# Four low parts of the second layer's output weights moved from VectorE to GpSimd

## The chip, the cores and the metric

The kernel runs on eight cores of one Trainium2 chip, the same program on each. A core has TensorE (products), VectorE and ScalarE (elementwise work), GpSimd (elementwise work and DMA issues) and SyncE (here it issues the weights' DMAs). Each core computes 128 of the 1024 tokens, with the tokens before it that these depend on. The metric is the device time of the slowest core in microseconds, as the median over runs.

## The reference

An encoder trunk of two layers with d_model 1024, in float32. The first layer mixes by retention, the second by sliding-window attention with 16 query heads, 2 key-value heads, sinks and a relative bias. Each is followed by layer norms, a squared-ReLU MLP (4096 wide) and a gated input embedding. What matters here is the end of the second layer's attention:

```
probs = jax.nn.softmax(jnp.concatenate([logits, sink], axis=-1), axis=-1)[..., :-1]
o = jnp.einsum('bnkgij,bnjkd->bnikgd', probs.astype(vb.dtype), vb).reshape(B, S, D_MODEL)
return o @ w_out
```

`w_out` has 1024x1024 elements.

## The kernel before

**Split weights.** Weights stream from HBM in chunks of 128x1024 float32 (512 KB, `CHUNKS`), and most are split into two parts of which TensorE takes products in its replicated-float32 type: the high part `wh` is `raw` rounded by a copy on ScalarE (L1164), the low part `wl` is `raw - wh`, a subtraction on VectorE (L1533). A product then takes three matmuls: high by high, high by low, low by high (`w_form`, L725, L728, L729).

**Order.** All queues are written out by hand. SyncE issues every chunk's DMA in the order of `CHUNKS` (L533), each once the buffer's last user is through: `released` waits for the count of low parts, `raw_lo`, in that order. ScalarE makes the high parts in the same order (`split`), and counts them in `raw_hi`; VectorE makes the low parts (its own `split`) and counts them in `raw_lo`. Both put the calls of `split` between their other work by hand. TensorE's `chunk` waits for the chunk's count of `raw_lo`, and when it is through with a pair of `wh` and `wl`, it counts `w_used`, for which ScalarE's next high part in that slot waits. There are nine such slots.

**The stretch of the change.** The output weights of the second layer's attention are eight chunks, `("swa_o", 0)` to `("swa_o", 7)`, here chunks 0 to 7. Heads are worked in four groups g of four (two for each key-value head and pair of rows). For a group: TensorE makes the logits (L993); VectorE adds the bias (L1959), adds the halo mask (L1964), takes the row maxima (L1966), combines them with the sinks (L1967, L1969, 128x4 elements; `maxima`); ScalarE takes the exponentials (L1405, `exps`); VectorE scales them by the reciprocal sums (L1974, L1975, L1977; `scaled_probs`); TensorE transposes them (L737), ScalarE copies (L1415), TensorE multiplies with the values (L1010, `heads`); ScalarE and VectorE take the high and low part of the result (L1421 and L1984, `heads_lo`); and `swa_out(g)` takes the products with chunks 2g and 2g + 1. VectorE's order before is:

```python
scaled_probs(1)
split(first_out)
queries_out(1)
split(first_out + 1)
maxima(2)
heads_lo(0)
maxima(3)
scaled_probs(2)
split(first_out + 2)
heads_lo(1)
scaled_probs(3)
split(AHEAD[first_out + 1])
```

The last of these makes chunks 3 to 6. GpSimd's last work is the issue of four DMAs early in the first layer's output products (L623). Behind the attention come the layer norm, the MLP in eight steps of eight chunks each, and the last norm and gate. The MLP's chunks reuse the raw buffers of chunks 0 to 7.

Of the kernel before, what the change touches and what calls it, by code (L numbers as in the profile page):

```python
# [22 lines left out]
F32 = mybir.dt.float32  # L23
F32R = mybir.dt.float32r
ACT = mybir.ActivationFunctionType
ALU = mybir.AluOpType
# [59 lines left out]
def direct(chunk):  # L86

    return chunk[0] in ("w_o", "ple_w0", "gate0", "swa_kv") or (chunk[0] == "up0" and chunk[1] < FIRST)


def chunk_plan():

    plan = [("w_k", 0), ("x_feat", 0), ("w_k", 1)] + [("x_feat", k) for k in range(1, KT)]
    plan += [("w_" + name, i) for name, i in KEYS_AND_QUERIES[2:]]
    plan += [("w_g", m) for m in range(RET_HEADS * DV_T)]
    for pair in range(PAIRS):
        plan += [("x_tok", t) for t in range(KT)]
        if pair == 0:
            plan += [("w_v", m) for m in range(2 * DV_T)]
    plan += [("w_v", 2 * DV_T + m) for m in range(2 * DV_T)]  # L100
    outs = [("w_o", 2 * m + c) for c in range(2) for m in range(FIRST_O)] + [("w_o", c) for c in range(2 * FIRST_O, 2 * KT)]
    early = W_SLOTS + 3
    for i, chunk in enumerate(outs):
        plan.append(chunk)
        n = i - (2 * KT - 1 - 2 * (early - 1))
        if n >= 0 and n % 2 == 0:
            plan.append(("up0", FIRST + n // 2))
    plan += [("up0", m) for m in range(FIRST)]
    plan += [("ple_w0", c) for c in range(2)]
    plan += [("up0", m) for m in range(FIRST + early, FF_T)]  # L110
    plan += [("down0", c) for c in range(4 * KT)]
    plan += [("ple_w1", c) for c in range(2)]
    plan += [("gate0", m) for m in range(KT)]
    plan += [("swa_kv", c) for c in range(2)]
    plan += [("swa_q", c) for c in range(2 * KT // 2)]
    plan += [("swa_o", c) for c in range(2 * KT // 2)]
    for j in range(UPS + 1):
        if j < UPS:
            plan += [("up1", 4 * j + c) for c in range(4)]
        if j > 0:  # L120
            plan += [("down1", 4 * (j - 1) + c) for c in (LAST_DOWN if j == UPS else range(4))]
    plan += [("gate1", c) for c in range(2 * KT // 2)]
    return plan
# [47 lines left out]
CHUNKS = chunk_plan()  # L171
IN_STREAM = [n for n, c in enumerate(CHUNKS) if c[0] != "x_feat" and not direct(c)]
# [2 lines left out]

DIRECT_STREAM = [n for n, c in enumerate(CHUNKS) if direct(c)]
SPLITS_UPTO = list(itertools.accumulate(not direct(c) for c in CHUNKS))
DIRECT_UPTO = list(itertools.accumulate(direct(c) for c in CHUNKS))
NTH = {c: n for n, c in enumerate(WEIGHTS)}

# [53 lines left out]
def slot_plan(count, slots, more, leave={}, gates={}):  # L234

    free, plan = [(s, None) for s in range(slots)], []
    for n in range(count):
        new = more.get(n, 0)
        free = [(slots + s, gates.get(n)) for s in range(new)] + free
        slots += new  # L240
        s, before = free.pop(0)
        plan.append((s, before))
        if n < leave.get(s, count):
            free.append((s, n))
    return plan


def ahead_plan(plan):

    upto, n = [], 0  # L250
    for c in range(len(plan)):
        while n < len(plan) and (plan[n][1] is None or plan[n][1] < c):
# [15 lines left out]
W_PLACE = slot_plan(len(WEIGHTS), W_SLOTS, dict.fromkeys(W_SINCE, 1), dict.fromkeys(W_BORROWED, V_LAST - W_SLOTS - 2),  # L268
                    dict(zip(W_SINCE, W_GATES)))
# [8 lines left out]
RAW_PLACE = slot_plan(len(CHUNKS), RAW_SLOTS,  # L278
                      {OUT_SINCE: RAW_OUT, LATE_SINCE: RAW_LATE, PARTS_SINCE: len(RAW_PARTS), RAW_SINCE: RAW_MORE},
                      dict.fromkeys(OUT_SLOTS, CHUNKS.index(("w_o", 2 * KT - 1)) - RAW_SLOTS - RAW_OUT)  # L280
                      | dict.fromkeys(LATE_SLOTS, CHUNKS.index(("up0", 3 * FIRST)))
                      | dict.fromkeys(PARTS_SLOTS, PARTS_UNTIL))
# [3 lines left out]
PART_LAST = {j: max(n for n, (s, _) in enumerate(RAW_PLACE) if s == slot) for j, slot in zip(RAW_PARTS, PARTS_SLOTS)}  # L286
# [8 lines left out]
def build(nc, given, out):  # L295
    ctx = ExitStack()
    with ctx:
# [7 lines left out]
        def fixed(name, shape, dt=F32):  # L305
            offset = edge[0]
            edge[0] += (4 * int(np.prod(shape[1:])) + 31) // 32 * 32
            return at(name, offset, shape, dt)
# [8 lines left out]
        wh = [fixed(f"wh{i}", [P, CHW], F32R) for i in range(W_SLOTS)]  # L317
        wl = [fixed(f"wl{i}", [P, CHW], F32R) for i in range(W_SLOTS)]
        raw = [fixed(f"raw{i}", [P, CHW]) for i in range(RAW_SLOTS)]
# [102 lines left out]
        def sem(name):  # L422
            return ctx.enter_context(nc.semaphore(name))
# [8 lines left out]
        turns_in, const_in, rows_in, rows_out, late_in, y_out = (  # L432
            sem(n) for n in ("turns_in", "const_in", "rows_in", "rows_out", "late_in", "y_out"))
        const_set, rows_set = sem("const_set"), sem("rows_set")
        raw_hi, raw_lo, w_used, direct_used = sem("raw_hi"), sem("raw_lo"), sem("w_used"), sem("direct_used")
        win_hi, win_lo = sem("win_hi"), sem("win_lo")
        lo_out, dve = sem("lo_out"), sem("dve")
# [28 lines left out]
        def full(engine, job):  # L466
            b, before = PLACE[job]
            engine.wait_ge(bank_full[b], before + 1)
            return b
# [6 lines left out]
        def released(engine, n):  # L476

            if direct(CHUNKS[n]):
                engine.wait_ge(direct_used, DIRECT_UPTO[n])
            else:  # L480
                engine.wait_ge(raw_lo, SPLITS_UPTO[n])

        def head_sums(h):

# [62 lines left out]
        def _(pool):  # L547
# [74 lines left out]
            for i in range(4):  # L622
                pool.dma_start(ln1[:, i, :], given["ln1"][i:i + 1, :].broadcast_to((P, D))).then_inc(late_in, 16)  # L623


        @block.tensor
        def _(pe):
# [11 lines left out]
            def chunk():  # L639

                n = started[0]
                started[0] += 1

                if n == 0:

                    pe.wait_ge(first_lo, 1)
                else:
                    pe.wait_ge(raw_lo, SPLITS_UPTO[IN_STREAM[n]])
                return W_PLACE[n][0]

            taken, owed = [0], [0]
# [457 lines left out]
            for i, part in enumerate(GATES[1:]):  # L1109
                b, n = bank(("gate1", 1 + i)), part.stop - part.start  # L1110
# [17 lines left out]
        def _(act):  # L1128
            done = [2, 1]
# [38 lines left out]
            def ahead(job):  # L1168
                split(AHEAD[last_chunk(job)])
# [295 lines left out]
            for j in range(UPS + 1):  # L1465
                if j > 0:
                    if j < UPS:
                        split(NTH["up1", 4 * j + 3])
                    b = full(act, ("h_turn", j - 1))
                    if j - 1 in RAW_PARTS:  # L1470

                        act.wait_ge(raw_lo, SPLITS_UPTO[PART_LAST[j - 1]])
                    act.activation(h1[:, 4 * (j - 1):4 * j, 0, :], ps[:, b, :].rearrange("p (a s) -> p a s", a=4),
                                   ACT.Copy).then_inc(ht_hi, 1)
                if j < UPS:
                    job = ("up1", j)

                    if j == 0:
                        split(NTH["up1", 5])
                    elif j == UPS - 1:  # L1480
                        split(NTH["down1", 4 * j - 2])
                    else:
                        ahead(job)
                    b = full(act, job)
                    if j >= 2:

                        act.wait_ge(hsq_done, j - 1)
                    act.activation(relu1[:, j % 2, :], ps[:, b, :], ACT.Relu).then_inc(relu_done, 1)
                    if j == 0:

                        act.mul(acc[:], acc[:], ALPHA).then_inc(rescaled, 1)
                if j == UPS - 1:

                    split(NTH["down1", 4 * j - 1])
                elif 0 < j < UPS:
                    split(AHEAD[NTH["down1", 4 * j - 1]])
# [13 lines left out]
        def _(dv):  # L1510
            done, step = [2, 1], [0]
# [7 lines left out]
            def split(upto):  # L1519

                while done[1] <= min(upto, len(WEIGHTS) - 1):
                    n, w = done
                    if direct(CHUNKS[n]):
                        done[0] += 1
                        continue
                    src = raw[RAW_PLACE[n][0]][:]
                    dv.wait_ge(raw_hi, SPLITS_UPTO[n])
                    if CHUNKS[n][0] == "x_feat":
                        hi, lo = xs[:, 0, CHUNKS[n][1], :], xs[:, 1, CHUNKS[n][1], :]
                    else:  # L1530
                        hi, lo = (a[W_PLACE[w][0]][:] for a in (wh, wl))
                        done[1] += 1
                    dv.tensor_tensor(lo, src, hi.bitcast(F32), ALU.subtract).then_inc(raw_lo, 1)  # L1533
                    done[0] += 1
# [688 lines left out]
```

## Time and profile before

| what | us |
|---|---|
| median of 3 runs | 680.98 (679.87 to 685.23) |
| profiled execution | 683.16 |
| its span, slowest core (7) | 681.4 |
| spans of the eight cores | 674.9 to 681.4 |
| TensorE busy | 654.3 (96%) |
| VectorE busy | 469.8 (69%) |
| ScalarE busy | 342.6 (50%) |
| GpSimd busy | 60.7 (9%) |
| subtractions L1533 on VectorE, raw to wl | 144.9 in 117, mean 1.248 |

The busy time of TensorE includes time in which it runs at a lower clock. Its clock is given as the share of full speed that was granted. A view of waits names what released an engine; a chain of waits goes back from the last instruction to what released each step. Times within the span are those of core 7 unless a line names another.

### The profile page before, as it was taken

How to read it: one execution, taken by the hardware profiler on the slowest of the kernel's cores; microseconds unless marked ns; L12 is line 12 of the kernel's file. 1: busy time of each engine (PE TensorE's matmuls, PEld its weight loads, DVE VectorE, ACT ScalarE, POOL GpSimd, SP SyncE). 2: the span in 40 equal slices, each digit the busy share in tenths (PEclk: the TensorE clock that was granted, in tenths of full speed). 3: DMA queues.
4: the chain of work that ended last, by engine and by line, in shares of the span. 5: the costliest groups of instructions: out<-in, count | busy, mean ns of one | idle time of the engine just before them, and what ended most of it. 6: DMA issues, size and time to landing. Idle time of an engine off the chain costs nothing.

```text
span 681.4 us, 10258 instructions; the slowest of 8 cores (674.9 to 681.4 us)
## 1 busy us (share of the span) xinstructions
PE 654.3 (96%) x3868; PEld 602.1 (88%) x3868; DVE 469.8 (69%) x710; ACT 342.6 (50%) x540; POOL 60.7 (9%) x76
## 2 busy tenths in 40 slices
PE   3999999999999999999899999999998889999997
PEld 2888888999999999999899999999997666888876
DVE  4564443687627796645568887666466888989897
ACT  4422221266524654314257665555255668687764
POOL 0064463400001000000200000000000000000000
PEclk9999999999999999999999999999999999999999
DMA  7944437178823855569974777887667996999980
GB/s 225 282 151 129 120 101 136 58 224 236 227 92 92 245 160 188 193 189 297 296 231 149 211 240 220 243 231 227 188 235 206 331 319 176 274 305 338 317 296 34
DMA packets 40497, 143.21 MB, mean 210 GB/s; under 512 B 4800, under 2 KB 5616, under 8 KB 40448
## 3 DMA queue, kind: packets, MB, share of 16 engines
q1 hardware_dynamic: 38160, 135.55, 64.7%
q0 software_dynamic: 2288, 7.00, 4.5%
q8 instruction: 31, 0.51, 0.3%
q14 instruction: 18, 0.15, 0.1%
HBM read 141.22 MB, written 1.31 MB: 209 GB/s over the span
## 4 chain that ended last, share of the span: by engine, by line
PE 80%; DMA 7%; DVE 6%; ACT 3%; issue 2%; POOL 1%; SPq 0%; DVEq 0%; ACTq 0%
PE ps L708 22%; PE ps L712 10%; PE ps L683 8%; PE ps L790 4%; PE ps L794 4%; PE ps L795 4%; DMA raw<-in_down 4%; PE ps L725 4%; PE ps L729 3%; PE ps L728 3%; PE ps L833 3%; PE ps L837 3%; PE ps L836 3%; DVE wl L1533 3%; DMA raw<-in_up 2%
## 5 line engine op out<-in xcount | busy, mean ns | idle before, releaser
L1533 DVE TENSOR_TENSOR wl<-raw,wh 128x1024 fp32r<-128x1024 f32 x117 | 144.9, 1248 | 37.0 <-ACT wh L1164 36.1
L1164 ACT ACTIVATE wh<-raw 128x1024 fp32r<-128x1024 f32 x117 | 122.8, 1055 | 94.0 <-PE ps L708 70.1
L708 PE MATMUL ps<-xw,wh 128*128 128x384 f32 x376 | 108.0, 360 | 1.3 <-DVE wl L1533 1.3
L712 PE MATMUL ps<-xw,wl 128*128 128x192 f32 x376 | 94.2, 250 | 0.0
L708 PEld LDWEIGHTS ps<-xw,wh 128*128 128x128 f32 x376 | 70.6, 188 | 1.7 <-issue 1.5
L712 PEld LDWEIGHTS ps<-xw,wl 128*128 128x128 f32 x376 | 71.8, 191 | 0.2
L790 PE MATMUL ps<-xs,wh 128*128 128x512 f32 x128 | 52.4, 409 | 10.6 <-DVE xs L1554 10.1
L708 PE MATMUL ps<-h,wh 128*128 128x384 f32 x216 | 62.4, 361 | 0.0
L712 PE MATMUL ps<-h,wl 128*128 128x192 f32 x216 | 54.5, 252 | 0.0
L794 PE MATMUL ps<-xs,wh 128*128 128x512 f32 x128 | 51.8, 405 | 0.0
L795 PE MATMUL ps<-xs,wl 128*128 128x512 f32 x128 | 51.7, 404 | 0.0
L712 PEld LDWEIGHTS ps<-h,wl 128*128 128x128 f32 x216 | 41.3, 191 | 0.0
L708 PEld LDWEIGHTS ps<-h,wh 128*128 128x128 f32 x216 | 40.5, 188 | 0.0
L790 PEld LDWEIGHTS ps<-xs,wh 128*128 128x128 f32 x128 | 24.9, 194 | 17.2 <-issue 10.4
L795 PEld LDWEIGHTS ps<-xs,wl 128*128 128x128 f32 x128 | 24.9, 195 | 6.0
L794 PEld LDWEIGHTS ps<-xs,wh 128*128 128x128 f32 x128 | 25.0, 195 | 5.6
L725 PE MATMUL ps<-wh,xt 128*128 128x512 f32 x62 | 25.9, 418 | 1.8 <-DVE wl L1533 1.3
L1533 DVE TENSOR_TENSOR wl<-raw_window,wh 128x1024 fp32r<-128x1024 f32 x19 | 22.6, 1220 | 3.2 <-ACT wh L1164 2.9
L1178 ACT ACTIVATE lo_half<-ps 128x192 f32<-128x192 f32 x40 | 13.0, 326 | 23.5 <-PE ps L712 23.5
L729 PE MATMUL ps<-wh,xt 128*128 128x512 f32 x62 | 24.5, 395 | 0.0
L728 PE MATMUL ps<-wl,xt 128*128 128x512 f32 x62 | 24.4, 393 | 0.0
L833 PE MATMUL ps<-dec,wh 128*128 128x384 f32 x72 | 24.1, 335 | 0.0
(346 smaller groups left out, 1525.8 us busy)
## 6 DMA issues: line engine op xcount, KB each, us to landing
raw<-in_down SPq DMA_DIRECT2D x41, 512.0 KB, 4.9
raw<-in_up SPq DMA_DIRECT2D x35, 512.0 KB, 7.2
raw<-in_w_g SPq DMA_DIRECT2D x16, 512.0 KB, 4.7
raw<-in_x_tok SPq DMA_DIRECT2D x16, 512.0 KB, 5.0
raw<-in_w_v SPq DMA_DIRECT2D x16, 512.0 KB, 4.3
raw_window<-in_up SPq DMA_DIRECT2D x9, 512.0 KB, 5.9
raw_window<-in_down SPq DMA_DIRECT2D x9, 512.0 KB, 12.1
raw<-in_w_q SPq DMA_DIRECT2D x8, 512.0 KB, 6.7
```

The lines of the kernel that those rows point to most:

```text
L683: mm = pe.matmul(ps[:, b, 0:columns], w[:, k % KT * P:(k % KT + 1) * P], right(k), start=k == 0, stop=end)
L708: first = pe.matmul(ps[:, b, 0:2 * WIN], wh[s][:, w], x, start=k == 0, stop=False)
L712: mm = pe.matmul(ps[:, b, WIN:2 * WIN], wl[s][:, w], x[:, 0], start=False, stop=k == chunks * KT - 1)
L725: first = pe.matmul(ps[:, b, :], xh_, w_hi, start=begin and c == a == 0, stop=False)
L728: release(pe.matmul(ps[:, b, :], xh_, w_lo, start=False, stop=False))
L729: mm = pe.matmul(ps[:, b, :], xl_, w_hi, start=False, stop=end and c == chunks - 1 and a == 1)
L790: first = pe.matmul(ps[:, b, :], wh[s][:, w], xs[:, 0, k, cut], start=k == 0, stop=False)
L794: pe.matmul(ps[:, b, :], wh[s][:, w], xs[:, 1, k, cut], start=False, stop=False)
L795: mm = pe.matmul(ps[:, b, :], wl[s][:, w], xs[:, 0, k, cut], start=False, stop=k == KT - 1)
L833: first = pe.matmul(to, wh[s][:, w], hi, start=j == 0, stop=False)
L1164: act.activation(wh[slot][:], raw[r][:], ACT.Copy).then_inc(raw_hi, 1)
L1533: dv.tensor_tensor(lo, src, hi.bitcast(F32), ALU.subtract).then_inc(raw_lo, 1)
```

## The change

GpSimd makes the low parts of chunks 0 to 3, at the end of its queue, each once ScalarE's high part is there, and counts them in a semaphore of its own, `pool_lo`. VectorE's `split` passes over them. Whoever waited for `raw_lo` now asks `low_part`, which waits for `pool_lo` for these four and otherwise for `raw_lo` with a count that leaves them out (`LOWS_UPTO`). SyncE, TensorE and ScalarE (L1472) are such waiters. Buffers, slots, chunk order and the arithmetic stay as they are.

```diff
--- before.py
+++ after.py
@@ -175,6 +175,8 @@
 
 DIRECT_STREAM = [n for n, c in enumerate(CHUNKS) if direct(c)]
 SPLITS_UPTO = list(itertools.accumulate(not direct(c) for c in CHUNKS))
+POOL_LOW = [CHUNKS.index(c) for c in (("swa_o", 0), ("swa_o", 1), ("swa_o", 2), ("swa_o", 3))]
+LOWS_UPTO = list(itertools.accumulate(not direct(c) and n not in POOL_LOW for n, c in enumerate(CHUNKS)))
 DIRECT_UPTO = list(itertools.accumulate(direct(c) for c in CHUNKS))
 NTH = {c: n for n, c in enumerate(WEIGHTS)}
 
@@ -432,6 +434,7 @@
         turns_in, const_in, rows_in, rows_out, late_in, y_out = (
             sem(n) for n in ("turns_in", "const_in", "rows_in", "rows_out", "late_in", "y_out"))
         const_set, rows_set = sem("const_set"), sem("rows_set")
+        pool_lo = sem("pool_lo")
         raw_hi, raw_lo, w_used, direct_used = sem("raw_hi"), sem("raw_lo"), sem("w_used"), sem("direct_used")
         win_hi, win_lo = sem("win_hi"), sem("win_lo")
         lo_out, dve = sem("lo_out"), sem("dve")
@@ -478,7 +481,14 @@
             if direct(CHUNKS[n]):
                 engine.wait_ge(direct_used, DIRECT_UPTO[n])
             else:
-                engine.wait_ge(raw_lo, SPLITS_UPTO[n])
+                low_part(engine, n)
+
+        def low_part(engine, n):
+
+            if n in POOL_LOW:
+                engine.wait_ge(pool_lo, POOL_LOW.index(n) + 1)
+            else:
+                engine.wait_ge(raw_lo, LOWS_UPTO[n])
 
         def head_sums(h):
 
@@ -622,6 +632,12 @@
             for i in range(4):
                 pool.dma_start(ln1[:, i, :], given["ln1"][i:i + 1, :].broadcast_to((P, D))).then_inc(late_in, 16)
 
+            for n in POOL_LOW:
+                slot = W_PLACE[IN_STREAM.index(n)][0]
+                pool.wait_ge(raw_hi, SPLITS_UPTO[n])
+                pool.tensor_tensor(wl[slot][:], raw[RAW_PLACE[n][0]][:], wh[slot][:].bitcast(F32),
+                                   ALU.subtract).then_inc(pool_lo, 1)
+
 
         @block.tensor
         def _(pe):
@@ -645,7 +661,7 @@
 
                     pe.wait_ge(first_lo, 1)
                 else:
-                    pe.wait_ge(raw_lo, SPLITS_UPTO[IN_STREAM[n]])
+                    low_part(pe, IN_STREAM[n])
                 return W_PLACE[n][0]
 
             taken, owed = [0], [0]
@@ -1469,7 +1485,7 @@
                     b = full(act, ("h_turn", j - 1))
                     if j - 1 in RAW_PARTS:
 
-                        act.wait_ge(raw_lo, SPLITS_UPTO[PART_LAST[j - 1]])
+                        low_part(act, PART_LAST[j - 1])
                     act.activation(h1[:, 4 * (j - 1):4 * j, 0, :], ps[:, b, :].rearrange("p (a s) -> p a s", a=4),
                                    ACT.Copy).then_inc(ht_hi, 1)
                 if j < UPS:
@@ -1522,6 +1538,10 @@
                     n, w = done
                     if direct(CHUNKS[n]):
                         done[0] += 1
+                        continue
+                    if n in POOL_LOW:
+                        done[0] += 1
+                        done[1] += 1
                         continue
                     src = raw[RAW_PLACE[n][0]][:]
                     dv.wait_ge(raw_hi, SPLITS_UPTO[n])
```

On VectorE, where the second attention's groups 1 to 3 are worked (`per_row` holds the row maxima and sums, `prob` the logits and probabilities, `ot` the heads, `wl` low parts), the order before was:

```order
513 L1533 TENSOR_TENSOR wl4_113<-raw_window2_66,wh4_112 128x1024
514 L1938 TENSOR_SCALAR qw_127<-ps 128x256 x2
515 L1533 TENSOR_TENSOR wl5_73<-raw_queries_108,wh5_72 128x1024
516 L1959 TENSOR_TENSOR prob_129<-ps,bias_143 128x256 x2
517 L1964 TENSOR_SCALAR prob_129<-prob_129,halo_98 128x2x64
518 L1966 TENSOR_REDUCE per_row_101<-prob_129 128x4
519 L1967 SCALAR_TENSOR_TENSOR per_row_101<-per_row_101,neg_sink_100 128x4
520 L1969 TENSOR_TENSOR per_row_101<-per_row_101,sink_99 128x4
521 L1984 TENSOR_TENSOR ot_135<-ps,ot_135 128x2x128
```

and is now, for the same stretch (lines are 20 further on):

```order
513 L1958 TENSOR_SCALAR qw_127<-ps 128x256 x2
514 L1979 TENSOR_TENSOR prob_129<-ps,bias_143 128x256 x2
515 L1984 TENSOR_SCALAR prob_129<-prob_129,halo_98 128x2x64
516 L1986 TENSOR_REDUCE per_row_101<-prob_129 128x4
517 L1987 SCALAR_TENSOR_TENSOR per_row_101<-per_row_101,neg_sink_100 128x4
518 L1989 TENSOR_TENSOR per_row_101<-per_row_101,sink_99 128x4
519 L2004 TENSOR_TENSOR ot_135<-ps,ot_135 128x2x128
```

The low parts of chunks 0 and 1 are gone from between the scaling of the queries and the logits; nothing else has moved. The end of the same stretch on VectorE, before:

```order
529 L1977 TENSOR_TENSOR prob_129<-prob_129,per_row_101 128x512
530 L1533 TENSOR_TENSOR wl1_53<-raw_far0_161,wh1_50 128x1024
531 L1984 TENSOR_TENSOR ot_135<-ps,ot_135 128x2x128
532 L1974 TENSOR_TENSOR per_row_101<-per_row_101 128x4
533 L1975 RECIPROCAL per_row_101<-per_row_101 128x4
534 L1977 TENSOR_TENSOR prob_129<-prob_129,per_row_101 128x512
535 L1533 TENSOR_TENSOR wl2_54<-raw_far1_162,wh2_51 128x1024
536 L1533 TENSOR_TENSOR wl0_52<-raw_part6_159,wh0_49 128x1024
```

Rows 530 and 535, the low parts of chunks 2 and 3, leave it, so that chunk 4 (row 536) follows the scaling of group 3 directly. On GpSimd the end of the queue is now:

```order
72 L631 DMA bias_143<-bias_rows 64x8x128
73 L633 DMA ln1_144<-in_ln1 128x1024 x4
74 L638 TENSOR_TENSOR wl4_113<-raw_window2_66,wh4_112 128x1024 [waits raw_hi]
75 L638 TENSOR_TENSOR wl5_73<-raw_queries_108,wh5_72 128x1024 [waits raw_hi]
76 L638 TENSOR_TENSOR wl1_53<-raw_far0_161,wh1_50 128x1024 [waits raw_hi]
77 L638 TENSOR_TENSOR wl2_54<-raw_far1_162,wh2_51 128x1024 [waits raw_hi]
```

The four rows 74 to 77 are new, and wait for high parts alone; the DMA issues of rows 72 and 73 were its last work before.

## Rows read from the trace of the kernel before

**Rows 1.** Chain of waits: start us, length us, engine, tile, line, instructions.
```profile
528.98 0.43 PE ps L725
...
537.72 0.65 PE ps L993 x7
...
538.39 0.77 DVE prob L1959 x2
...
547.23 1.15 DVE wl L1533
...
548.42 0.50 PE ps L725
```
**Rows 2.** Timeline of VectorE: start us, length us, line, operation, [idle before, releaser].
```profile
537.11 1.23 DVE L1533 TENSOR_TENSOR wl<-raw_queries,wh 128x1024 fp32r<-128x1024 f32 x1 [0.48 <-ACT wh L1164]
...
540.30 0.17 DVE L1967 SCALAR_TENSOR_TENSOR per_row<-per_row,neg_sink 128x4 f32<-128x4 f32 x1
...
545.56 0.42 DVE L1984 TENSOR_TENSOR ot<-ps,ot 128x256 fp32r<-128x256 f32 x1
...
546.54 0.69 DVE L1977 TENSOR_TENSOR prob<-prob,per_row 128x512 f32<-128x512 f32 x1
```
**Rows 3.** Timeline of ScalarE: high parts of chunks 1 to 3 and of heads.
```profile
536.02 1.06 ACT L1164 ACTIVATE wh<-raw_queries 128x1024 fp32r<-128x1024 f32 x1 [0.18 <-ACT pt L1415]
...
537.25 1.05 ACT L1164 ACTIVATE wh<-raw_far 128x1024 fp32r<-128x1024 f32 x1
...
545.17 0.36 ACT L1421 ACTIVATE ot<-ps 128x256 fp32r<-128x256 f32 x1
545.43 1.05 ACT L1164 ACTIVATE wh<-raw_far 128x1024 fp32r<-128x1024 f32 x1
```
**Rows 4.** Timeline of TensorE, first product with the output weights, and heads.
```profile
541.06 0.50 PE L725 MATMUL ps<-wh,ot 128*128 128x512 f32 x1 [1.56 <-DVE ot L1984]
...
544.05 0.69 PE L1010 MATMUL ps<-pt,vn 128*64 128x64 f32 x16
```
**Rows 5.** Timeline of GpSimd in the keys' stage.
```profile
99.43 2.29 POOL L572 TENSOR_TENSOR kr<-kr,rot 128x512 f32<-128x512 f32 x1
101.67 1.30 POOL L573 TENSOR_TENSOR kr<-kr,rot 128x512 f32<-128x512 f32 x1
...
105.03 0.60 POOL L582 TENSOR_TENSOR zbuf<-summed,sinb 128x192 f32<-128x192 f32 x1
```
**Rows 6.** Timeline of VectorE beside them.
```profile
100.47 0.35 DVE L1544 TENSOR_TENSOR summed<-ps,lo_half 128x192 f32<-128x192 f32 x1
...
101.74 2.32 DVE L1533 TENSOR_TENSOR wl<-raw,wh 128x1024 fp32r<-128x1024 f32 x1 [0.66 <-ACT wh L1164]
```
**Rows 7.** Timeline of TensorE, first logits, behind its longest gap in this attention.
```profile
525.92 1.48 PE L993 MATMUL ps<-kt,qw 64*128 64x128 f32 x16 [1.97 <-DVE qw L1938]
```
**Rows 8.** Windows, core 7: stretch, its us, TensorE busy, granted clock, DMA share, GB/s.
```profile
527.00:528.00 1.00, 1.00 (x5) 0.50 0.82 299
```
**Rows 9.** Windows of all cores, same columns: core 0 (two rows), then core 7.
```profile
520.00:531.00 11.00, 8.22 (x53) 1.00 0.99 293
538.00:545.00 7.00, 5.64 (x38) 1.00 0.99 363
...
520.00:531.00 11.00, 9.03 (x51) 0.84 0.97 274
```
**Rows 10.** Windows, core 7: us, busy PE, PEld, DVE, ACT, POOL, clock, DMA share, GB/s.
```profile
540.00:548.00 8.00, 5.93 (x38) 4.18 (x38) 7.22 (x19) 6.54 (x23) 0.00 (x0) 1.00 0.99 329
...
560.00:568.00 8.00, 7.01 (x33) 4.74 (x32) 7.27 (x14) 5.40 (x8) 0.00 (x0) 1.00 0.48 176
...
604.00:660.00 56.00, 54.97 (x255) 44.51 (x254) 50.29 (x49) 40.20 (x45) 0.00 (x0) 1.00 0.99 328
```
**Rows 11.** Timeline of SyncE's DMA issues.
```profile
545.65 3.07 SPq L533 DMA_DIRECT2D raw_far<-in_down  x2
```
**Rows 12.** Waits of TensorE, 570 to 664 us: total us, times, longest.
```profile
PE ps L725 <- DVE wl L1533: 0.9, 2, 0.6
```

## The prediction

> **What bounds the kernel now.** I began with the page: TensorE is busy for 96% of the span, so time is lost only where it waits or runs at a lower clock. I then read the chain of waits in the stretch that the change touches, the four output-weight chunks 0 to 3 of the second layer's attention (536 to 557 us). There the chain leaves TensorE. From 538.39 it runs through VectorE's work on the logits of query groups 2 and 3 and then the low part of chunk 3 (547.23 for 1.15 us), which releases the product at 548.42 [rows 1]. The reader is to see that this stretch hangs on latency: VectorE, ScalarE and TensorE hand small pieces to each other, and TensorE waits 1.56 us before the first product with the output weights [rows 4]. The last view is the tail. DMA idles about half of 560 to 568 us and is busy for 0.99 of 604 to 660 [rows 10], yet TensorE is busy for 54.97 of those 56 us. So work that comes later at 550 comes later at the end.
>
> **What is taken off VectorE: nothing is gained.** Four subtractions of 1.22 to 1.23 us leave it, and each must have stood in the way to be worth anything.
> - Chunk 0 stands ahead of the scaling of the queries, which waits for TensorE and ScalarE anyway. It is worth nothing.
> - Chunk 1 runs from 537.11 to 538.34 [rows 2], and the logits' first operation starts at 538.39, released by TensorE's products [rows 1]. If I mistrust that releaser, taking the subtraction away brings at most about 0.3 us; I take 0.
> - Chunk 2 stands ahead of the low part of head group 1. That one needs ScalarE's high part, which runs from 545.17 for 0.36 us [rows 3], so it can't start before 545.53, and it starts at 545.56 [rows 2]. Worth 0.
> - Chunk 3 is on the chain with 1.15 us. It isn't saved but moved, see below.
>
> **What GpSimd pays for one subtraction.** The trace has no 128x1024 operation on GpSimd. Undisturbed, 512 columns take 1.30 us and 192 take 0.60 [rows 5], or 2.19 ns for each further column: 1.30 + 512 x 0.00219 = 2.4 us. Bounds from the same rows: not under 1.30 (half the work), not over 2 x 2.29 = 4.6 (two halves, each held up as the worst row is). I take 2.4, since the two clean rows set it and the longer rows have a cause of their own, the next point.
>
> The Trainium skill's GPSIMD Engine Reference (section Performance versus the Vector engine) has 4497 ns for a two-input operation of 2048 columns; half of that would be an estimate of 2.25 us, and the sum would come out some 0.4 us lower.
>
> **The two engines hold each other up.** In the keys' stage a GpSimd operation of 512 columns that meets a subtraction of VectorE takes 2.29 instead of 1.30 us (99.43), and the subtraction that starts at 101.74, 0.07 us after a GpSimd operation, takes 2.32 instead of 1.22 us: it ran only when the other had ended at 102.97 [rows 5, 6]. One waits for the whole of the other. Operations of VectorE with one input in PSUM aren't stretched: the one at 100.47 takes its 0.35 us in the middle of GpSimd's [rows 6]. The open question is whether VectorE's four-element operations on the softmax's row maxima, which read two SBUF inputs (L1967, 0.17 us at 540.30), wait as well. No row shows it. Below, that is 0; above, it is the whole of a GpSimd operation. I take the wait, because their operands lie as those of the subtraction do.
>
> The Trainium skill's SBUF — State Buffer (section Who interferes with whom) states this rule, that a VectorE instruction with two SBUF inputs and a GpSimd instruction that reads SBUF exclude each other for a whole instruction. By that rule size doesn't matter and the term is paid in full; the long operations of the trace agree (2.32 against 1.22 us).
>
> **First delay, before chunks 0 and 1 are used: 1.6 us.** ScalarE's high part of chunk 1 ends at 536.02 + 1.06 = 537.08, that of chunk 2 at 537.25 + 1.05 = 538.30 [rows 3]. GpSimd takes chunk 1 from about 537.2 to 539.6, and straight after it chunk 2, to 542.0. At 540.30 VectorE comes to L1967 [rows 2] and waits until 542.0 instead, less 0.1 for what is already under way. Behind it in VectorE's queue stand the low part of head group 0, for which TensorE waits, and the maxima of group 3, for which ScalarE's exponentials and through them everything to chunk 3 wait. So +1.6 us: TensorE's first product with the output weights goes from 541.06 to about 542.7.
>
> **Second delay, the clock: 1.0 us.** TensorE's gap before that product grows from 1.56 to some 3.2 us. After the kernel's other gap, of 1.97 us ahead of 525.92 [rows 7], the granted clock of core 7 stands at 0.50 in 527 to 528 [rows 8], which is 1.2 of 2.4 GHz. Over 520 to 531 six of the eight cores show a fall, with a mean as core 7's (0.84), and cores 0 and 5 show 1.00. Over 538 to 545, with the gap of 1.56, all eight show 1.00 [rows 9]. With 3.2 us I expect the fall on most cores. A step between products is then 0.43 us [rows 1], at full clock half of that, and the low clock lasted some 3 us: 7 x 0.2 = 1.4 us. Group 1's heads end on TensorE at 544.05 + 0.69 = 544.74 and ScalarE takes them at 545.17 [rows 3, 4], so 0.4 of it is hidden; 1.0 stays.
>
> **Third delay, chunk 3: 1.2 us.** Its high part ends at 545.43 + 1.05 = 546.48 [rows 3]. GpSimd could start at 546.6, but VectorE begins the scaling of group 3 (L1977, two SBUF inputs) at 546.54, for 0.69 us [rows 2]. GpSimd gets in at 547.2 and ends at 549.6, where VectorE ended at about 548.4. Had GpSimd gone first it would end at 549.0, a delay of 0.6 (below); the upper end is the full 2.4 with nothing in its way earlier. I take 1.2, since VectorE is 0.1 us ahead. What is late next: chunk 4's subtraction on VectorE, which now follows chunk 3's at once, waits to 549.6 too, and behind it stand chunks 5 and 6 and the low part of group 2, all 1.2 us later. The transposes on TensorE reach that low part by their own path, 1.2 us late as well. They tie, so this is counted once.
>
> **SyncE and the rest.** The waits for a free raw buffer follow the low parts in order. Chunk 0's and 1's come 1 us later; chunk 2's comes at 542 instead of 545.6, and the transfer issued at 545.65 [rows 11] goes some 3 us earlier, into queues that are full (0.99 busy from 540 to 548 [rows 10]). The total of bytes in flight doesn't grow, because the buffers behind it are freed by later chunks. Taken as 0.
>
> **Sum.** 1.6 + 1.0 + 1.2 = 3.8 us. The profiled execution took 683.16 us (span 681.4), 2.2 over the median of 680.98: it becomes 687.0, and the median 680.98 + 3.8 = **684.8 us**. The tail can take back at most about 0.9 us, which is what TensorE waits there for low parts [rows 12].
>
> **Rivals.**
> - *No fall of the clock*: for it, cores 0 and 5 kept it after 1.97 us. 1.6 + 1.2 = 2.8, 683.8 us. Chance 0.15.
> - *The four-element operations don't wait*: then the first two delays vanish and the third alone is left, 1.2 us (0.6 if GpSimd goes first): 681.6 to 682.2 us. Against it, the two inputs in SBUF. Chance 0.17.
> - *Covered*: the earlier transfer and the tail's waits take back most of it, 680.5 to 681.5 us. Against it, TensorE is busy in 98% of the tail. Chance 0.08.
> - *Faster*: GpSimd's operation takes only the lower bound of 1.30 us. Then chunk 2 ends by 539.8, ahead of L1967, chunk 3 ends at 547.9 (-0.5), and the earlier transfer saves one chunk's time in the DMA-bound tail, 524 KB / 328 GB/s = 1.6 us. 678.9 us. It decides below about 1.5 us for an operation; two clean rows speak against it. Chance 0.05.
> - *Slower by over 1%*: GpSimd's operation costs x us instead of 2.4. Two operations stand before L1967 or just behind it and one before chunk 3's product, so the sum is 3.8 + 3(x - 2.4); it passes 6.8 at x = 3.4, and at the upper bound of 4.6 it gives 10.4, 691 us. A second fall of the clock in the gap before chunk 3's product, which grows by 1.2 us, would add up to 1.4. Chance 0.10.
>
> The forecast as summed keeps 0.45. Over 1% is 6.8 us (1% is about what a measurement of this kernel can tell from no change). Faster by that: 0.01; within: 0.88; slower: 0.11. The range leaves out the faster rival, most of the covered one and the one over 1%: 681.2 to 687.2.
>
> **What would show it.** On the changed kernel's page GpSimd has four more operations, each of about 2.4 us (the mean may be 2.6 with its waits). In VectorE's timeline the first four-element operation after the third group's maximum shows some 1.8 us instead of 0.17, and the idle time of TensorE before its first output-weight product is near 3.2 us. The windows of 1 us behind that gap show a granted clock of 0.5 on most cores. The product with chunk 3 waits for GpSimd. I am wrong if the four-element operation keeps 0.17 us, if the clock stays at 1.00, or if the delay seen at the end of this stretch is not found at the end of the kernel.

## The result

| | before | after |
|---|---|---|
| median, us | 680.87 (679.27 to 772.29, 42 runs) | 685.3 (682.91 to 775.43, 42 runs) |
| ratio | | 1.0054, 95% interval 1.004 to 1.0069 |
| profiled execution, us | 683.16 | 684.71 |
| its span, slowest core | 681.4 | 682.9 |

The ratio is formed without the runs in which a whole die ran at a low clock; these make up the long ends of the ranges. By it the change costs 0.0054 x 680.87 = 3.7 us (2.7 to 4.7 by the interval). The forecast was 3.8 and 684.8 us, and 687.0 us for the profiled execution, which took 684.71.

The two profiled spans alone, 681.4 and 682.9 us, give no price: in the profile before, core 7 came to the first logits at 525.92 us, where the seven others were there at 520.50 to 524.15, and it took 1.0 us more than they did at the end. So stretches are compared below, core by core.

The page of the changed kernel, whose columns are those of the table before:

```profile
span 682.9 us, 10258 instructions; the slowest of 8 cores (678.3 to 682.9 us)
PE 656.5 (96%) x3868; PEld 604.6 (89%) x3868; DVE 467.2 (68%) x706; ACT 341.5 (50%) x540; POOL 70.8 (10%) x80
```

VectorE has four operations fewer and is busy only 2.6 us less, although the four took 4.9: something stretches others (the two pages are of different cores, 7 and 5). GpSimd's timeline on the slowest core, core 5:

```profile
531.92 2.56 POOL L638 TENSOR_TENSOR wl<-raw_window,wh 128x1024 fp32r<-128x1024 f32 x1 [199.28 <-ACT wh L1180]
535.09 2.37 POOL L638 TENSOR_TENSOR wl<-raw_queries,wh 128x1024 fp32r<-128x1024 f32 x1 [0.61 <-ACT wh L1180]
537.40 2.35 POOL L638 TENSOR_TENSOR wl<-raw_far,wh 128x1024 fp32r<-128x1024 f32 x1
548.01 2.90 POOL L638 TENSOR_TENSOR wl<-raw_far,wh 128x1024 fp32r<-128x1024 f32 x1 [8.26 <-ACT wh L1180]
```

The two that nothing holds up take 2.37 and 2.35 us; the first and the last begin while VectorE scales probabilities and contain that wait. VectorE's timeline beside them:

```profile
537.19 0.35 DVE L1984 TENSOR_SCALAR prob<-prob,halo 128x128 f32<-128x128 f32 x1
537.57 0.69 DVE L1986 TENSOR_REDUCE per_row<-prob 128x4 f32<-128x512 f32 x1
538.29 1.48 DVE L1987 SCALAR_TENSOR_TENSOR per_row<-per_row,neg_sink 128x4 f32<-128x4 f32 x1
...
548.00 0.69 DVE L1997 TENSOR_TENSOR prob<-prob,per_row 128x512 f32<-128x512 f32 x1
549.69 2.31 DVE L1553 TENSOR_TENSOR wl<-raw_part,wh 128x1024 fp32r<-128x1024 f32 x1 [0.99 <-ACT wh L1180]
```

The row at 538.29 is that of 540.30 in [rows 2]: 1.48 us for four elements, which end when GpSimd's chunk 2 does (537.40 + 2.35 = 539.75). All eight cores show 1.48 there. The row at 549.69 is chunk 4, held up until GpSimd's chunk 3 ends at 550.91. The maximum (L1986) takes 0.69 us in the middle of GpSimd's work, as it does without it. The mask operation (L1984) takes 0.35 us; in VectorE's timeline of the kernel before it is this row:

```profile
539.26 0.29 DVE L1964 TENSOR_SCALAR prob<-prob,halo 128x128 f32<-128x128 f32 x1
```

TensorE's timeline answers to [rows 4]:

```profile
540.37 0.79 PE L741 MATMUL ps<-wh,ot 128*128 128x512 f32 x1 [2.94 <-DVE ot L2004]
...
550.97 0.50 PE L741 MATMUL ps<-wh,ot 128*128 128x512 f32 x1 [1.80 <-POOL wl L638]
```

The gap of 1.56 us is 2.94, and the wait before chunk 3's product is 1.80 and released by GpSimd. The granted clock in windows of all cores, with the columns of [rows 9], here core 0, core 4 and core 7:

```profile
535.00:546.00 11.00, 7.71 (x42) 0.84 0.85 286
546.00:556.00 10.00, 8.09 (x57) 0.83 0.62 162
...
535.00:546.00 11.00, 6.54 (x43) 1.00 0.84 292
546.00:556.00 10.00, 8.71 (x58) 0.83 0.71 214
...
535.00:546.00 11.00, 7.20 (x54) 1.00 0.99 353
546.00:556.00 10.00, 8.00 (x62) 1.00 0.67 180
```

Core 0's clock fell behind both gaps, core 4's behind the second alone, core 7's behind neither. To price this I took three points from each core's timeline: the start of the first logits, the first output-weight product and the identity products ahead of the norm (557.78 on core 7 before), and the end of its span.

| us | before, 8 cores | after: no fall (core 7) | first gap only (1, 2, 6) | second only (4) | two falls, or one long (0, 3 and 5) |
|---|---|---|---|---|---|
| first logits to first output-weight product | 14.66 to 15.15 | 16.51 | 16.05 to 16.51 | 16.52 | 16.50 to 16.53 |
| from there to the identity products | 16.72 to 16.77 | 17.81 | 18.97 to 19.04 | 19.36 | 19.95 to 19.97 |
| from there to the end | 122.52 to 122.67, once 123.62 | 122.58 | 122.59 to 122.61 | 122.60 | 122.56 to 122.91 |

The spread of 0.45 us in the first row, before as after, is a fall behind the gap of 1.97 us ahead of the first logits, which some cores have and others don't. Cores 0 and 3 have two falls, core 5 one long one (0.69 over 535 to 546). The middle row is 19.26 us in the mean of the eight cores, 1.4 over core 7's. The last row says that nothing of what is lost is given back later.

### The profile page after: what moved, and what is told of

The parts are those of the page before. It is cut to its first block, busy times and chain, and to the rows that moved or that the text cites. A ratio compares the mean times of both kernels' runs of the same rounds, so it can differ in the third digit from the quotient of the medians.

```text
span 682.9 us, 10258 instructions; the slowest of 8 cores (678.3 to 682.9 us)
## 1 busy us (share of the span) xinstructions
PE 656.5 (96%) x3868; PEld 604.6 (89%) x3868; DVE 467.2 (68%) x706; ACT 341.5 (50%) x540; POOL 70.8 (10%) x80
## 3 DMA queue, kind: packets, MB, share of 16 engines
HBM read 141.22 MB, written 1.31 MB: 209 GB/s over the span
## 4 chain that ended last, share of the span: by engine, by line
PE 89%; DVE 3%; issue 2%; DMA 2%; ACT 2%; POOL 1%; POOLq 0%; SPq 0%; ACTq 0%; DVEq 0%
PE ps L724 22%; PE ps L699 11%; PE ps L728 10%; PE ps L741 5%; PE ps L745 5%; PE ps L744 5%; PE ps L806 5%; PE ps L811 4%; PE ps L810 4%; PE ps L849 3%; PE ps L852 3%; PE ps L853 3%; PE ps L833 2%; DVE wl L1553 1%; DMA raw<-in_x_feat 1%
## 5 line engine op out<-in xcount | busy, mean ns | idle before, releaser
L724 PE MATMUL ps<-xw,wh 128*128 128x384 f32 x376 | 110.2, 365 | 2.0 <-DVE wl L1553 2.0
L806 PE MATMUL ps<-xs,wh 128*128 128x512 f32 x128 | 51.7, 404 | 10.3 <-DVE xs L1574 10.3
L810 PE MATMUL ps<-xs,wh 128*128 128x512 f32 x128 | 51.0, 398 | 0.0
L853 PE MATMUL ps<-dec,wl 128*128 128x384 f32 x72 | 23.8, 331 | 0.0
```

Source lines behind the costliest of these rows:

```text
L724: first = pe.matmul(ps[:, b, 0:2 * WIN], wh[s][:, w], x, start=k == 0, stop=False)
L806: first = pe.matmul(ps[:, b, :], wh[s][:, w], xs[:, 0, k, cut], start=k == 0, stop=False)
L810: pe.matmul(ps[:, b, :], wh[s][:, w], xs[:, 1, k, cut], start=False, stop=False)
```

## Experiments

The theory: the first delay is a collision of VectorE's four-element operation with GpSimd's chunk 2, the second is the clock behind the longer gaps, the third is chunk 3's late low part. The rivals were that chunk 3 alone, or the collision alone, makes the loss, that GpSimd's slowness does wherever it stands, and that the clock's falls are hidden. The kernels with chunk 3, with 0 to 2, with 0 and 1 and with chunk 2 later were measured together on one chip (set 1), the last three below (fills over the maxima, chunk 3 early, the same with the fillings) together on another (set 3), the others before them on that one (set 2). Beside the ratios I give the mean over all cores' spans in the runs that the ratio uses, less that of the kernel before in the same set, since the time of the slowest core alone scatters more. By the scatter of the runs these differences are good to 0.3 to 0.6 us either way.

**One chunk on GpSimd: chunk 3.**

```diff
-POOL_LOW = [... ("swa_o", 0), ("swa_o", 1), ("swa_o", 2), ("swa_o", 3) ...]
+POOL_LOW = [... ("swa_o", 3), ...]
```

> GpSimd makes the low part of chunk 3 alone; chunks 0 to 2 are VectorE's as before. Theory (three delays: a four-element operation of VectorE waits for GpSimd's chunk 2, 1.4 us; TensorE's clock falls after the longer gap, 1.2 us; chunk 3 comes late, 1.1 us): only the third is left. First output-weight product behind a gap of 1.56 us as before, TensorE waits 1.8 us for GpSimd before chunk 3's product, from the first output-weight product to the identity products 17.8 us on a core whose clock holds (16.7 before). Time +1.1 us, up to +2.6 if the clock falls after the gap of 1.8 us on the slowest core: ratio 1.0016 to 1.004. Rival (chunk 3 is no matter, the collision at chunk 2 and the clock make all of it): ratio 1.000.

Ratio 1.004 (1.0025 to 1.0056), mean span +1.95 us. TensorE's timeline and windows of core 3:

```profile
546.52 0.50 PE L741 MATMUL ps<-wh,ot 128*128 128x512 f32 x1 [1.80 <-POOL wl L638]
```

```profile
548.00:549.00 1.00, 1.00 (x4) 0.50 0.79 319
549.00:550.00 1.00, 1.00 (x9) 0.50 1.01 270
```

The gap before the first output-weight product is 1.55 to 1.56 us and the stretch behind it 17.86 us on cores 0 and 4, whose clock holds: +1.1 us is the pure third delay. On the other six the clock falls behind the gap of 1.8 us, and they need 18.96 to 19.33. The rival that chunk 3 is no matter falls. What the theory had only as its upper bound is here the common case: the second gap costs the clock too.

**Three chunks: 0, 1 and 2.** The same line, without `("swa_o", 3)`.

> GpSimd makes chunks 0 to 2, chunk 3 stays on VectorE. Theory: first and second delay are left. The four-element operation of group 2 takes 1.48 us, the gap before the first output-weight product is 2.94 us, the clock falls behind it on about six of eight cores, and the chunk-3 product waits for VectorE 0.7 us as before. Time +1.4 to +2.6 us: ratio 1.002 to 1.004. Rival (chunk 3 alone makes the loss): ratio 1.000, gap 1.56 us.

Ratio 1.0041 (1.0028 to 1.0054), mean span +2.11 us. VectorE's timeline of core 0, then TensorE's:

```profile
534.52 1.48 DVE L1987 SCALAR_TENSOR_TENSOR per_row<-per_row,neg_sink 128x4 f32<-128x4 f32 x1
```

```profile
536.59 0.58 PE L741 MATMUL ps<-wh,ot 128*128 128x512 f32 x1 [2.93 <-DVE ot L2004]
```

The collision and the gap are those of the changed kernel; the stretch behind the gap is 16.73 us on core 1, whose clock holds, and 17.76 to 17.93 on the seven others. A fall there costs 1.0 to 1.2 us. The two parts together give 1.0081 by the ratios, above the 1.0054 of the whole and inside the interval of its 1.007 in set 2. By the mean spans they give 1.95 + 2.11 = 4.1 us, as the whole does there (4.10). So the parts add up as far as this can be measured. Whether a fall behind the first gap makes one behind the second rarer is not shown: behind the second it fell on six of the 13 cores that had fallen behind the first, in two profiles of the changed kernel, and on two of the three others.

**Two chunks: 0 and 1.** The same line with these two.

> GpSimd makes chunks 0 and 1 only. Theory: GpSimd's chunk 1 ends ahead of the four-element operation and nothing follows it, so no delay at all: that operation takes 0.17 us, the gap is 1.55 to 1.6 us, the clock holds behind it. Time within 0.3 us of before: ratio 0.9995 to 1.0005. Rival (any 128x1024 subtraction on GpSimd in this stretch costs, by contention or by its later release of raw buffers to the DMAs): +0.5 us or more, ratio above 1.0007.

Ratio 1.0013 (1.000 to 1.0026), mean span +0.31 us. The four-element operation takes 0.16 us and the gap is 1.61 to 1.62, 0.06 longer than before, because the mask operation ahead of it, which meets the end of GpSimd's chunk 1, takes 0.34 to 0.35 instead of 0.29 us. Of the 0.31 us that is a small part; the clock fell behind this gap on cores 3 and 4, which need 17.9 us for the next stretch, and in none of the eight cores of the profile before. That the clock would hold was expected and missed. The ratio lies above the 1.0005 of the theory, and its interval takes in theory and rival; the timeline shows no cost of GpSimd's operations beyond the 0.06 us and the two falls, whose 1.15 us on two of eight cores are 0.3 us in the mean.

**Chunk 2 later.** All four chunks, and:

```diff
+                if CHUNKS[n] == ("swa_o", 2):
+                    pool.wait_ge(max_done, 3)
                 pool.wait_ge(raw_hi, SPLITS_UPTO[n])
```

> The changed kernel with one more wait: GpSimd begins chunk 2 only when VectorE has finished the maxima of group 2. The same four subtractions on the same engine. Theory: the first delay goes (the operation of group 2 takes 0.17 us) and with it the second; the gap is 1.6 us again; chunk 2's subtraction ends before the maxima of group 3 reach their own four-element operation, or holds it up by under 0.2 us. The third delay stays: +1.1 to +1.3 us against the kernel before (to +2.6 where the clock falls after the gap before chunk 3), ratio 1.0016 to 1.004, and 1 to 2.5 us faster than the changed kernel. Rival (the price is GpSimd's slowness itself, not the collision): as slow as the changed kernel, ratio 1.0054, or slower, since chunk 2 comes later.

Ratio 1.0033 (1.0012 to 1.0053), mean span +2.40 us. The first delay is gone: 0.16 us for the operation, a gap of 1.62. But the next mask operation is held up by chunk 2's subtraction. GpSimd and VectorE on core 0:

```profile
537.80 2.40 POOL L640 TENSOR_TENSOR wl<-raw_far,wh 128x1024 fp32r<-128x1024 f32 x1 [1.28 <-DVE per_row L1991]
539.14 1.15 DVE L1986 TENSOR_SCALAR prob<-prob,halo 128x128 f32<-128x128 f32 x1
```

It reads one tensor, and I had counted two-input operations alone. That is 0.86 us: cores 3 and 7, without a fall, need 18.72 and 18.68 us, which is 16.7 + 1.1 + 0.9. The expectation of 1.1 to 1.3 without a fall was missed for this reason; they paid 2.0. The ratio alone lies in the expected range. The clock fell right behind the first gap on four cores (1, 2, 4 and 5).

**TensorE kept busy in both gaps of the changed kernel.**

```diff
             turn_probs(1)
+            keep_busy(("p_turn", 2), 11, idt)
             swa_out(0)
...
                 for c in range(2):
+                    if (g, c) == (1, 1):
+                        keep_busy(("p_turn", 3), 6, idt)
```

> The changed kernel with 11 identity products on TensorE in the gap before the first output-weight product (2.94 us) and 6 in the gap before chunk 3's product (1.8 us), into banks that are free then; they take 0.24 us each and end before what TensorE waits for. Theory (the changed kernel pays 1.4 us by collision, 1.1 us by chunk 3 and the rest by falls of the clock behind these two gaps): the clock holds behind both, and 2.5 us against the kernel before are left, ratio 1.0035 to 1.004; 1 to 2 us faster than the changed kernel of this call. From the first output-weight product to the identity products of the norm 17.8 us on every core. Rival (the clock's falls cost nothing, since the time lies elsewhere): as slow as the changed kernel, ratio 1.0054, and still over 18.5 us in that stretch.

Ratio 1.0054 (1.0032 to 1.0075), mean span +2.72 us, median 682.11. The first gap's fillings and the product behind them, on core 0, then the windows of all cores for core 0:

```profile
534.18 2.62 PE L763 MATMUL ps<-idt 128*128 128x128 f32 x22
537.29 0.50 PE L741 MATMUL ps<-wh,ot 128*128 128x512 f32 x1 [0.49 <-DVE ot L2007]
```

```profile
535.00:546.00 11.00, 9.29 (x68) 1.00 0.84 294
546.00:556.00 10.00, 9.65 (x74) 1.00 0.88 243
```

All eight cores hold 1.00 there and need 17.83 to 17.87 us from the first output-weight product on. The price without the clock is thus 2.5 us by the timeline, 2.7 by the spans. The ratio missed: 1.0054 where I expected 1.0035 to 1.004, and it is the number of the rival. What speaks against the rival is its other sign, over 18.5 us in that stretch, and the comparison with the changed kernel beside it, next.

**The changed kernel again, in the same set.**

> The changed kernel as it is, on the chip of this call, as the measure for the two others. Theory: ratio 1.0054 within its interval, gap 2.94 us, clock falls behind it on most cores. Rival: another chip shows no falls, and a ratio of 1.0036.

Ratio 1.007 (1.0052 to 1.0088), mean span +4.10 us, median 683.88. All eight cores show 18.97 to 20.39 us in that stretch, where the filled kernel had 17.83 to 17.87. The difference of the two mean spans, 4.10 - 2.72 = 1.4 us (0.7 to 2.1 by the scatter of the runs), is what the falls cost. The intervals of the ratios overlap, so this rests on the mean spans and on the timelines; the stretch alone gives 1.8 us in the mean of the eight cores here and 1.4 in the first profile of the changed kernel.

**The kernel before, kept busy in its two gaps.** 7 identity products before `logits(0)`, 5 before `swa_out(0)`.

> The kernel before with 7 identity products in the gap of 1.97 us before the first logits and 5 in the gap of 1.56 us before the first output-weight product. In the kernel before, the clock falls behind the first of these gaps on about half the cores, which costs them 0.45 us up to the first output-weight product. Theory (falls behind gaps are paid): that 0.45 us goes, the mean granted clock is 0.999 or more on every core, ratio 0.9985 to 0.9995. Rival (a fall is hidden where others are waited for): ratio 0.9997 to 1.0003.

Ratio 1.0011 (0.9996 to 1.0026), mean span -0.16 us. The stretch from the first logits on takes 14.63 to 14.70 us on all cores, so the 0.45 us of those that fell did go. The time doesn't show it, and the expected ratio of 0.9985 to 0.9995 was missed. In the mean over eight cores, of which six fell in the profile before, some 0.3 us was to be gained, and the -0.16 us can be parted neither from that nor from 0.

**Fills in place of chunk 2's subtraction.**

```diff
-                pool.tensor_tensor(wl[slot][:], raw..., wh..., ALU.subtract)
...
+                    for part in range(4):
+                        done = pool.memset(wl[slot][:, part * 256:(part + 1) * 256].bitcast(F32), 0.0)
```

> The changed kernel with GpSimd's subtraction of chunk 2 replaced by four fills of 256 columns of the same tile (the low part of chunk 2 is left out of the result): work that writes SBUF and reads none. Theory (two inputs of VectorE from SBUF against an SBUF read of GpSimd): VectorE's four-element operation of group 2 takes its 0.17 us though GpSimd is busy, and the gap before the first output-weight product is 1.6 us. Rival (any GpSimd operation under way holds it up): it waits for the end of the fill that runs then. A fill is perhaps a quarter of 1 us, so the wait would be a few tenths at most if they are short; the fills have to be seen to overlap it for the run to decide.

One run, 682.97 us. GpSimd's timeline on core 0, then VectorE's:

```profile
532.45 2.37 POOL L643 TENSOR_TENSOR wl<-raw_queries,wh 128x1024 fp32r<-128x1024 f32 x1 [0.38 <-ACT wh L1185]
534.75 1.07 POOL L640 MEMSET wl<- 128x256 f32 x4
```

```profile
534.55 1.35 DVE L1989 TENSOR_SCALAR prob<-prob,halo 128x128 f32<-128x128 f32 x1
...
536.66 0.16 DVE L1992 SCALAR_TENSOR_TENSOR per_row<-per_row,neg_sink 128x4 f32<-128x4 f32 x1
```

The fills ended at 535.82, before the four-element operation, so they didn't test it. They held up the mask operation instead, for 1.06 us on all eight cores, and the gap before the first output-weight product was 2.62 us where I expected 1.6.

**Fills over the maxima.** The same, with 16 fills of 64 columns, begun when the mask operation is done.

> The changed kernel with GpSimd's subtraction of chunk 2 replaced by 16 fills of 64 columns of the same tile (its low part is left out of the result), begun when VectorE has finished adding the mask in group 2, so that they run while VectorE takes the maxima and comes to its four-element operation 0.7 us later. Theory (two SBUF inputs on VectorE are held up by GpSimd's reads of SBUF alone): that operation takes 0.17 us with fills before and behind it. Rival (any GpSimd work on SBUF holds it up): it waits for the end of the fills, 1 us or more, as VectorE's one-input mask operation waited 1.06 us for four fills.

One run, 680.66 us. Core 0, GpSimd and VectorE:

```profile
534.00 1.45 POOL L644 MEMSET wl<- 128x64 f32 x16 [0.20 <-DVE prob L1993]
```

```profile
534.63 0.16 DVE L1997 SCALAR_TENSOR_TENSOR per_row<-per_row,neg_sink 128x4 f32<-128x4 f32 x1
534.83 0.16 DVE L1999 TENSOR_TENSOR per_row<-per_row,sink 128x4 f32<-128x4 f32 x1
```

Both two-input operations run in the midst of the fills. A GpSimd subtraction held the first of them up, fills didn't: it takes 0.16 us on all eight cores. The fills are short, 0.09 us each, so the end of a single one would have been a wait of under 0.1 us, and none is seen. The longer fills of the run before (0.27 us each) did hold up the one-input mask operation. Both kernels were run once.

**Chunk 3 early.** GpSimd makes chunks 0, 1 and 3:

```diff
+                if CHUNKS[n] == ("swa_o", 3):
+                    pool.wait_ge(max_done, 3)
...
-            split(first_out + 2)
+            split(first_out + 3)
             exps(2)
             turned_probs(1)
             exps(3)
             heads_hi(1)
-            split(first_out + 3)
```

> GpSimd makes chunks 0, 1 and 3, VectorE makes chunk 2 as before. ScalarE makes chunk 3's high part right after chunk 2's, where it waits for 2.4 us before, and GpSimd begins chunk 3 when VectorE has finished the maxima of group 2. Theory (what costs is where GpSimd's operation falls: on VectorE's two-input operations, or behind a late high part): neither happens, the chunk-3 product doesn't wait, and 0.7 us of TensorE's wait before it goes: from the first output-weight product to the identity products of the norm 16.0 us (16.7 before). Time against the kernel before -0.6 us, plus the few falls of the clock that a gap of 1.62 us brought in the run with chunks 0 and 1: ratio 0.999 to 1.0005, and 2 to 4 us faster than the changed kernel. Rival (GpSimd's part costs wherever it stands): ratio over 1.0015.

Ratio 1.001 (0.9991 to 1.0029), mean span +0.36 us. GpSimd's and VectorE's timelines of core 0:

```profile
536.34 2.38 POOL L640 TENSOR_TENSOR wl<-raw_far,wh 128x1024 fp32r<-128x1024 f32 x1 [1.27 <-DVE per_row L1990]
```

```profile
537.68 1.13 DVE L1985 TENSOR_SCALAR prob<-prob,halo 128x128 f32<-128x128 f32 x1
```

Chunk 3's product no longer waits, but the mask operation of group 3, held up for 0.84 us, gives the 0.7 us back: 16.60 to 16.66 us on five cores where I expected 16.0 (16.7 before), and 17.21 to 17.28 on the three whose clock fell behind the gap of 1.62 us (0, 5 and 6). The ratio lies just above the expected 0.999 to 1.0005, and its interval reaches past the rival's 1.0015. With three of the four subtractions on GpSimd the kernel loses some 0.4 us instead of 4, so slowness as such is not the main cause. The edit moves ScalarE's work as well, though: what it brings covers the collision.

**The same with the fillings.**

> The kernel of the run before this one with 7 identity products in the gap before the first logits and 5 in the gap before the first output-weight product. Theory: no fall of the clock is left behind these gaps, granted clock 0.999 to 1.000 on every core, 16.0 us from the first output-weight product to the norm's identity products, and the stretch from the first logits to that product 14.7 us on every core. Ratio 0.998 to 0.9995. Rival (the slowest core is set elsewhere): ratio 1.000 to 1.0015, as with the fillings in the kernel before.

Ratio 1.0014 (0.9999 to 1.0029), mean span -0.05 us; 16.58 to 16.64 us (16.0 expected) and 14.71 to 14.75 us on the eight cores. The clock held on all of them, but the expected ratio of 0.998 to 0.9995 was missed and lies where the rival had it. No version measured faster than the kernel before.

## Why the prediction was right, and where its terms were off

- **Nothing gained on VectorE**: right. With chunks 0 and 1 on GpSimd, TensorE's first output-weight product came no earlier (14.71 to 14.74 us behind the first logits where the clock held, 14.66 to 14.67 before).
- **GpSimd's operation, 2.4 us**: 2.35 to 2.37 measured (2.40 at most in the experiments), so the slope from 192 and 512 columns held. The Trainium skill's GPSIMD Engine Reference (section Performance versus the Vector engine) has 4497 ns for 2048 columns; the estimate of half of it, 2.25 us, was a little short.
- **First delay, 1.6 us**: right in mechanism, the gap grew by 1.38: 1.31 from the four-element operation (1.48 against 0.17 us) and 0.06 from the mask operation. The wait came out shorter than forecast, since GpSimd started chunk 1 sooner and needed 0.03 to 0.05 us less for each chunk. The open question was settled as taken: the four-element operation waits for all that is left of GpSimd's. The Trainium skill (SBUF — State Buffer, section Who interferes with whom) states that a VectorE instruction with two SBUF inputs contends with a GpSimd instruction that reads SBUF, and not with one that only writes it. This case agrees in both: 1.48 us beside a subtraction, 0.16 under fills.
- **Second delay, 1.0 us**: right in mechanism and too small. The clock fell behind the first gap on most cores, as forecast (six and seven of eight in two profiles). The step that failed is the place of the cost. One fall behind the first gap costs 1.2 us (18.97 to 19.04 against 17.81), and the gap before chunk 3's product, which I had left to the rival of over 1%, brings falls of its own: three cores of the changed kernel's profile, six of the kernel with chunk 3 alone. All falls together cost 1.4 us in the mean span (0.7 to 2.1).
- **Third delay, 1.2 us**: 1.1 measured (17.81 against 16.72 to 16.77, and 17.86 with chunk 3 alone). VectorE did come first, as worked out. Which of the two tied paths sets it, chunk 3's product or the later chunks on VectorE, was not tested.
- **SyncE's earlier transfer, 0, and the tail that passes everything on**: both right, 122.6 us from the identity products to the end in nearly every core of every kernel.
- **Sum, 3.8 us**: by these terms 1.38 + 1.09 + 1.4 = 3.9; the ratio says 3.7, and 4.8 in set 2 (1.007). The near hit is partly luck of the terms, since 0.3 too much stood against 0.4 too little.
- **Missing in the working**: the mask operation, as one more that GpSimd holds up. It cost only 0.06 us here, where it met GpSimd's last tenths, and 0.8 to 1.1 us in three of the experiments.

## What to carry to other kernels

Before work is moved to an idle GpSimd, list what VectorE runs in the same microseconds. An operation of four elements with two SBUF inputs, and a scalar operation of 128 columns from SBUF to SBUF, waited here for all that was left of GpSimd's subtraction. If such an operation sits on a latency chain, the wait goes into the time. An engine that is twice as slow (2.36 against 1.22 us) can take work only off a place that isn't on the path; here chunk 3's low part was on it. And when a gap of TensorE grows, add the clock: look on all cores for falls behind gaps of like length, and count every gap that grows.

## What the runs showed of the hardware that I had not expected

- A one-input scalar operation of VectorE from SBUF to SBUF (128x128, 0.29 us) waits for GpSimd's subtraction (1.13 and 1.15 us) and for GpSimd's fills (1.35 us), while a two-input one of 128x4 waited for a subtraction (1.48 us) and not for fills (0.16 us).
- In the run with four fills the mask operation was already waiting when GpSimd's subtraction ended at 534.82, and it was let in only behind all four; with a subtraction following, at the same offset, it was let in between the two (0.35 us). Why is open.
- The clock falls behind a gap on some cores and not on others of the same run: behind 1.62 us on two, four, three and one of eight cores in four kernels with the same gap, behind 1.56 us on none of eight in two profiles.
- Part of it goes with what came some 15 us before. Behind 2.94 us (three profiles) the clock fell on all 11 cores where it had held behind the gap of 1.97 us ahead of the first logits, and on nine of the 13 where it had fallen there. Behind 1.62 us it fell on nine of 19 and on one of 13. With the gap of 1.56 us only four of the 16 cores had held, so these two profiles don't show that 1.56 us is short enough. No run was made to test this, and the reason is open.
